# Four late modulation products moved to the start of the banded attention, a shorter set in the gated linear attention, and last stores issued by SyncE

## The diff under test

Of the 27 sets of modulation products, gla now works eight, at steps 0, 3, 4, 6, 7, 8, 9 and 10, with three weight buffers in place of two. The last four (the scale and the gate of layer 1's feed-forward) are loaded into free memory during the body's projections of layer 1 and worked at the start of swa, each in a PSUM bank of its own. The body's last four results are stored by SyncE; the stage no longer waits for its stores, and the loads of swa wait for them instead. ScalarE issues the seven key and value loads of the first group, SyncE the rest. In proj, the four small "low" products, which made two pairs in succession, stand between the query products, one at a time. In na the sets start one pair later and the second set's load goes ahead of the bias load.

The diff, cut to the changed lines ("..." marks what is left out):

```diff
@@ -91,7 +91,9 @@
...
 MOD_NA = 15
-MOD_GLA = len(MOD_REST) - MOD_NA
+MOD_GLA = 8
+MOD_LAST = 4 * KD
+MOD_SWA = len(MOD_REST) - MOD_NA - MOD_GLA
@@ -238,10 +240,14 @@
...
         scale = sb(f"{name}_scale", [P, P])
-        prob, pt = two("prob", [P, 896]), [sb(f"{name}_pt{r}", [P, 7 * P]) for r in range(4)]
+        prob = two("prob", [P, 896])
+        if banded:
+            q_sw, k_sw = two("q_sw", [P, CHUNKS, QT]), two("k_sw", [P, KT])
+            below = RING * D + 2 * KD * EDGED + 4 * CHUNKS * QT + 6 * KT + 2 * len(v_tiles) * VC + P + 2 * 896
+            sb(f"{name}_held", [P, LATE + KD * QTOK + REGION - below])
+        pt = [sb(f"{name}_pt{r}", [P, 7 * P]) for r in range(4)]
...
         if banded:
-            q_sw, k_sw = two("q_sw", [P, CHUNKS, QT]), two("k_sw", [P, KT])
@@ -295,6 +301,26 @@
...
         mod_rows = ps_y[:, 0:MOD_COLS]
+        mod_bank = [ps_s[1][:, 512:512 + MOD_COLS], ps_o[:, 0:MOD_COLS], ps_p[:, 0:MOD_COLS], ps_p[:, 512:512 + MOD_COLS]]
+        mod_part = [prob[n // 2][:, n % 2 * MOD_COLS:(n % 2 + 1) * MOD_COLS] for n in range(MOD_SWA)]
+        mod_derived, bank_zero = sem("mod_derived"), sem("bank_zero")
...
+        def rows_stored(eng, g):
+            for r in range(4):
+                eng.wait_ge(net.stored[r], 16 * net.stores[r])
+            for n in ((0, 2) if g < 2 else range(len(net.last_stored))):
+                eng.wait_ge(net.last_stored[n], 16)
...
+        def load_keys(eng, g):
+            r = g % 2
+            kr, vr = (net.proj1_d[b + g * HEAD:b + (g + 1) * HEAD, :] for b in (0, KV * HEAD))
+            kswap = kr.rearrange("(h two) t -> two h t", two=2)
+            for h in range(2):
+                eng.dma_start(k[r][halves[h], :], kr).then_inc(ld[r], 16)
+                for odd in range(2):
+                    eng.dma_start(k_sw[r][h * HALF + odd:(h + 1) * HALF:2, :], kswap[1 - odd]).then_inc(ld[r], 16)
+            eng.dma_start(vt[r][:], vr).then_inc(ld[r], 16)
@@ -354,6 +380,7 @@
...
                         sp.wait_ge(maxed, UG * (g - 1))
+                    rows_stored(sp, g)
@@ -364,13 +391,8 @@
...
                             inc(sp.dma_start(q_sw[r][odd::2], swap[1 - odd]))
-                        kr, vr = (d[b + g * HEAD:b + (g + 1) * HEAD, :] for d, b in ((k_d, 0), (v_d, KV * HEAD)))
-                        kswap = kr.rearrange("(h two) t -> two h t", two=2)
-                        for h in range(2):
-                            inc(sp.dma_start(k[r][halves[h], :], kr))
-                            for odd in range(2):
-                                inc(sp.dma_start(k_sw[r][h * HALF + odd:(h + 1) * HALF:2, :], kswap[1 - odd]))
-                        inc(sp.dma_start(vt[r][:], vr))
+                        if g:
+                            load_keys(sp, g)
@@ -406,6 +428,7 @@
...
                         sp.wait_ge(ld[r], 16 * N_LD)
+                    sp.wait_ge(net.x2_stored, 16)
@@ -488,6 +511,8 @@
...
                         pe.wait_ge(probs, u - 1)
+                    if u == 1:
+                        pe.wait_ge(mod_added, 1)
@@ -508,6 +533,8 @@
...
                         pe.wait_ge(pt_b, u)
+                    else:
+                        pe.wait_ge(mod_added, MOD_SWA)
@@ -541,7 +568,21 @@
...
 
+                def mod_product_at(n):
+                    pe.wait_ge(bank_zero, n + 1)
+                    mod_product(net, pe, mod_bank[n], net.late_mods[n]).then_inc(mod_product_s, 1)
...
+                def mod_turn_at(n):
+                    pe.wait_ge(mod_copied, n + 1)
+                    mod_turn(net, pe, mod_part[n], mod_bank[n]).then_inc(mod_turned, 1)
...
+                pe.wait_ge(net.late_mods_in, 16 * MOD_SWA)
+                mod_product_at(0)
+                for n in range(1, MOD_SWA):
+                    mod_product_at(n)
+                    mod_turn_at(n - 1)
                 values(0, 0)
+                mod_turn_at(MOD_SWA - 1)
@@ -617,7 +658,13 @@
...
                         act.activation(hi, x, ACT.Copy).then_inc(first_hi, 1)
+                rows_stored(act, 0)
+                load_keys(act, 0)
+                for n in range(MOD_SWA):
+                    act.wait_ge(mod_product_s, n + 1)
+                    act.activation(mod_part[n], mod_bank[n], ACT.Copy).then_inc(mod_copied, 1)
                 values(0)
+                act.wait_ge(mod_turned, MOD_SWA)
@@ -634,10 +681,21 @@
...
             def _(dve):
+                def mod_sum_at(n):
+                    dve.wait_ge(mod_turned, n + 1)
+                    mod_sum(net, dve, mod_bank[n], mod_at(MOD_NA + MOD_GLA + n)).then_inc(mod_added, 1)
...
                 if banded:
+                    for n in range(MOD_SWA):
+                        dve.memset(mod_bank[n], 0.0).then_inc(bank_zero, 1)
+                    for n in range(MOD_SWA - 1):
+                        mod_sum_at(n)
...
                     rotate(dve, 0)
+                    mod_sum_at(MOD_SWA - 1)
+                    dve.wait_ge(mod_added, MOD_SWA)
+                    mod_derive(net, dve, 1, MOD_LAST, 6 * KD, [(1, 1), (1, 2)], mod_derived, 0)
@@ -733,7 +791,7 @@
...
 HALF_TILES = TOK // P // 2
-P_JOBS = [("z", 0), ("key", 0), ("key", 1), ("query", 0), ("query", 1), ("na_query", 0)] + [("low", n) for n in (0, 2, 1, 3)] \
+P_JOBS = [("z", 0), ("key", 0), ("key", 1), ("low", 0), ("query", 0), ("low", 2), ("query", 1), ("low", 1), ("na_query", 0), ("low", 3)] \
@@ -1073,18 +1131,14 @@
...
                     if kind[j] == "low":
-                        if P_JOBS[j][1] < 2:
-                            evacuated(pe, 0)
-                            evacuated(pe, j - 1)
-                            pe.wait_ge(wa_in, 32)
-                            c = P_JOBS[j][1]
-                            for a in range(0, TOK, 512):
-                                z = min(a + 512, TOK)
-                                for d in range(2):
-                                    rows = slice(32 * d, 32 * d + RANK)
-                                    m = pe.matmul(ps[(j + d) % 2][:, a:z], wa[rows, c * P:(c + 1) * P], z_sb[rows, a:z], start=True, stop=True)
-                                    if z == TOK:
-                                        m.then_inc(mm, 1)
+                        d, c = divmod(P_JOBS[j][1], 2)
+                        evacuated(pe, 0)
+                        pe.wait_ge(wa_in, 32)
+                        rows = slice(32 * d, 32 * d + RANK)
+                        for a in range(0, TOK, 512):
+                            z = min(a + 512, TOK)
+                            m = pe.matmul(ps[j % 2][:, a:z], wa[rows, c * P:(c + 1) * P], z_sb[rows, a:z], start=True, stop=True)
+                        m.then_inc(mm, 1)
@@ -1441,7 +1495,7 @@
...
         N_LD, SPLITS = 2, 2
-        mod_pairs = [1 + (PAIRS - 2) * n // (MOD_NA - 1) for n in range(MOD_NA)]
+        mod_pairs = [2 + (PAIRS - 3) * n // (MOD_NA - 1) for n in range(MOD_NA)]
@@ -1490,8 +1544,8 @@
...
                 load_first_mod(0)
+                load_first_mod(1)
                 load_bias(1)
-                load_first_mod(1)
@@ -1760,7 +1814,8 @@
...
         att = [sb(f"{name}_att{n}", [P, 512])[:].rearrange("p (h c q) -> p h c q", h=2, c=PAIRS) for n in range(2)]
-        w_mod = [sb(f"{name}_w_mod{r}", [P, KD, MOD_COLS]) for r in range(2)]
+        MOD_SLOTS = 3
+        w_mod = [sb(f"{name}_w_mod{r}", [P, KD, MOD_COLS]) for r in range(MOD_SLOTS)]
@@ -1783,14 +1838,16 @@
...
              "ds_mm", "st", "st_pe", "o_mm", "o_ev", "o_sum", "sq", "ms", "rstd", "normed", "y_tr", "y_ev"))
-        mod_in = [sem(f"mod_in{r}") for r in range(2)]
+        mod_in = [sem(f"mod_in{r}") for r in range(MOD_SLOTS)]
...
         mod_bank = ps_t[0][:, 0:MOD_COLS]
-        w_of = lambda n: w_mod[(n - 1) % 2] if n else first_mod
+        w_of = lambda n: w_mod[(n - 1) % MOD_SLOTS] if n else first_mod
+        MOD_STEPS = (0, 3, 4, 6, 7, 8, 9, 10)
+        mods_at = lambda N: [n for n in range(MOD_GLA) if MOD_STEPS[n] == N]
...
             if n:
-                eng.wait_ge(mod_in[(n - 1) % 2], 16 * ((n - 1) // 2 + 1))
+                eng.wait_ge(mod_in[(n - 1) % MOD_SLOTS], 16 * ((n - 1) // MOD_SLOTS + 1))
@@ -1813,22 +1870,24 @@
...
                 def load_mod(n):
-                    mod_load(net, sp, w_of(n), *MOD_REST[MOD_NA + n]).then_inc(mod_in[(n - 1) % 2], 16)
+                    mod_load(net, sp, w_of(n), *MOD_REST[MOD_NA + n]).then_inc(mod_in[(n - 1) % MOD_SLOTS], 16)
...
                 load_v(NT, VT, outer_v, outer_v_in)
+                load(3, 1, ko[1], ko_in[1])
                 load_mod(1)
-                load(3, 1, ko[1], ko_in[1])
+                load(2, 1, kd[1], kd_in[1])
                 load_mod(2)
-                load(2, 1, kd[1], kd_in[1])
...
                 load(1, 1, kt[1], kt_in[1])
+                load_mod(3)
...
                     sp.wait_ge(net.na_stored[r], 16 * (NA_HEADS // 4))
+                sp.wait_ge(mod_product_s, 3)
@@ -1975,9 +2034,11 @@
...
```

(61 more changed lines are left out.)

## What the kernel has to compute

```python
def reference(x, c, ctx, c_ctx, w_mod, b_mod, ...):
    s_lat, s_ctx = jax.nn.silu(c), jax.nn.silu(c_ctx)
    for i in range(DEPTH):
        m_l = jnp.split((s_lat @ w_mod[i] + b_mod[i])[:, None, :], 6, axis=-1)
        m_c = jnp.split(s_ctx @ w_mod[i] + b_mod[i], 6, axis=-1)
        hl = modulate(rmsnorm(xl, g_mix_pre[i]), m_l[0], m_l[1])
        hc = modulate(rmsnorm(xc, g_mix_pre[i]), m_c[0], m_c[1])
        # layer 0: 8 neighbourhood heads || 4 gated linear attention heads
        # layer 1: sliding window attention, 16 heads, 4 key-value heads, a sink logit, rotary
        yc, yl = mixer(hc, hl)
        xl = xl + m_l[2] * rmsnorm(yl @ w_out[i], g_mix_post[i])
        hl = modulate(rmsnorm(xl, g_ffn_pre[i]), m_l[3], m_l[4])
        xl = xl + m_l[5] * rmsnorm(conv_ffn(hl, w_up[i], conv_w[i], conv_b[i], w_down[i]), g_ffn_post[i])
        # the same for the context stream, in layer 0 only
    return xl
```

## Baseline

| | before |
|---|---|
| median of 3 runs | 1545.65 us |
| the profiled execution | 1539.54 us |
| its span, slowest core (core 4) | 1537.7 us |
| spans of the 8 cores | 1524.2 to 1537.7 us |
| mean granted TensorE clock, core 4 | 0.942 |
| TensorE busy | 1348.9 us (88%) |
| VectorE / ScalarE / GpSimd busy | 753.6 / 579.3 / 274.2 us |
| HBM read, written | 216.88 MB, 24.16 MB |

### One profiled run, no edit

One profiled execution on the slowest core, in us unless ns is written; L12 is line 12 of the kernel. 1 busy time (PEld: TensorE's weight loads), 2 busy tenths in 40 slices (PEclk: granted clock), 3 DMA queues, 4 the chain that ended last, 5 costly groups with the idle time before them and its releaser, 6 DMA issues. The chain is left out here.

```text
span 1537.7 us, 25398 instructions; the slowest of 8 cores (1524.2 to 1537.7 us)
## 1 busy us (share of the span) xinstructions
PE 1348.9 (88%) x10308; PEld 1233.4 (80%) x10308; DVE 753.6 (49%) x1458; ACT 579.3 (38%) x1077; POOL 274.2 (18%) x313
## 2 busy tenths in 40 slices
PE   3797999998789888697799999999998895786998
PEld 2596999997466665497699999999998894576996
DVE  3814741123345445566765454456336651563447
ACT  3425230023345413254443343335433432342446
POOL 0001432201000002123320111011333132320110
PEclk9897999999999899898799999999998998798999
DMA  9421354565686798533232222226545445484782
GB/s 302 135 82 37 117 189 136 183 187 158 205 252 196 249 303 275 177 124 110 69 99 77 92 80 80 89 80 189 157 150 131 139 141 158 106 260 161 262 292 83
DMA packets 97572, 242.69 MB, mean 158 GB/s; under 512 B 7696, under 2 KB 45744, under 8 KB 97328
## 3 DMA queue, kind: packets, MB, share of 16 engines
q1 hardware_dynamic: 67536, 180.99, 37.7%
q10 hardware_dynamic: 22880, 34.08, 7.2%
q0 software_dynamic: 7040, 25.99, 5.1%
HBM read 216.88 MB, written 24.16 MB: 157 GB/s over the span
## 5 line engine op out<-in xcount | busy, mean ns | idle before, releaser
L2334 PE MATMUL body_ps<-body_region,body_w_hi 128*128 128x388 f32 (+1 forms) x2496 | 522.7, 315 | 19.1 <-DVE body_w_lo L2447 5.9
L2334 PEld LDWEIGHTS body_ps<-body_region,body_w_hi 128*128 128x128 f32 x2496 | 405.7, 192 | 23.2 <-ACT late L2421 5.6
L2334 PE MATMUL body_ps<-body_region,body_w_lo 128*128 128x388 f32 (+1 forms) x1248 | 344.7, 314 | 0.0
L2334 PEld LDWEIGHTS body_ps<-body_region,body_w_lo 128*128 128x128 f32 x1248 | 219.2, 192 | 0.0
L2447 DVE TENSOR_TENSOR body_w_lo<-late,body_w_hi 128x1024 fp32r<-128x1024 f32 (+1 forms) x124 | 151.2, 1222 | 97.4 <-ACT body_w_hi L2356 97.3
L1098 PEld LDWEIGHTS proj_ps<-proj_mem 128*128 128x128 f32 x1440 | 174.9, 194 | 3.9 <-ACT kv_rows L993 3.9
L1098 PE MATMUL proj_ps<-proj_mem 128*128 128x256 f32 x1440 | 175.1, 285 | 3.2 <-DVE kv_rows L1243 3.2
L2356 ACT ACTIVATE body_w_hi<-late 128x1024 fp32r<-128x1024 f32 (+1 forms) x124 | 127.4, 1028 | 88.7 <-PE body_ps L2334 71.9
L2561 DVE SCALAR_TENSOR_TENSOR y_rows<-body_ps,pcol,y_rows 128x387 f32<-128x387 f32 (+1 forms) x176 | 87.0, 545 | 136.2 <-ACT y_rows L2427 135.5
L1040 PE MATMUL proj_ps<-proj_mem 128*128 128x256 f32 (+2 forms) x696 | 115.3, 328 | 8.4 <-DVE proj_mem L1143 8.4
L1040 PEld LDWEIGHTS proj_ps<-proj_mem 128*128 128x128 f32 x696 | 108.1, 191 | 15.2 <-issue 8.6
(11 more groups left out here) (324 smaller groups left out, 1843.3 us busy)
## 6 DMA issues: line engine op xcount, KB each, us to landing
late<-in_w_up SPq DMA_DIRECT2D x52, 512.0 KB, 3.5
ring<-in_w_up SPq DMA_DIRECT2D x44, 512.0 KB, 5.0
na_w_mod<-in_w_mod ACTq DMA_DIRECT2D x12, 1536.0 KB, 10.9
late<-in_w_dn SPq DMA_DIRECT2D x32, 512.0 KB, 3.6
gla_w_mod<-in_w_mod ACTq DMA_DIRECT2D x9, 1536.0 KB, 13.8
proj_raw_mem<-in_w_p SPq DMA_DIRECT2D x25, 512.0 KB, 4.6
ring<-in_w_dn SPq DMA_DIRECT2D x22, 512.0 KB, 5.1
late<-in_w_o SPq DMA_DIRECT2D x16, 512.0 KB, 3.5
```

What stands on the lines that cost most here:

```text
L2334: m = pe.matmul(at(j, s), wt[n % CUTS][:, w], h[s][:, K, :], start=(K == 0 and i == 0), stop=(K == kt - 1 and i == 2))
```

## Expected

The prediction took the kernel to be bound by TensorE, with the change acting where it stands still. Gla -18, proj -10, border -5 and body +10 sum to -23 us, 1522.65 us; predicted 1522 us, range 1508 to 1538.

## Measured

Change in run time: -1.1%.

The changed kernel took 1534.32 us in the median of four runs (1523.39 to 1547.61), the kernel before 1542.58 us (four runs, 1537.9 to 1568.7). In two of the four runs of the changed kernel one die had a lower clock and took longer, which raises the median, and the ratio leaves such runs out. It is 0.989, with a 95% interval of 0.9853 to 0.9927: faster by about 17 us, clear of the noise and under 2%. The profiled execution took 1525.02 us against 1539.54 before (-14.5 us).

The account below looks back on a forecast made before the run.

Parts of the forecast that it names:

- the four places: Where TensorE's time was to change: gla -18 us, proj -10 us, border to swa -5 us, body +10 us.
- gla, forecast -18 us: In gla: four fewer sets take away 8.0 us of TensorE's work, and 10 of 13.7 us of waits go.
- The body, forecast +10 us: Body's end: 26 us of late transfers, about 5 us unseen before the queries, half the remainder hidden: +10 us.
- proj, forecast -10 us: In proj: waits of 4.70 and 3.25 us go as query products fill them, with some lower clock: -10 us.
- The border, forecast -5 us: Border to swa: loads some 6 us earlier by two issuers and no landing of stores; VectorE's sums first: -5 us.
- The strongest way to the other side: Body and border: transfers stall the weight ring 26 us, border stays, 3 us more there: about 1547 us.

Follow-up runs that it names:

- the five variants of it: Changed kernel with twelve gla sets (0.9912), those with eight loads (0.9904), eight at steps 0 to 7 (0.9989), one late transfer (0.9795), three behind the last weight block (0.9859).
- the two kernels without this part: The kernel before (1542.58 us), and the kernel before with only the four late transfers added, read by nobody (1560.46, 1562.39, 1586.68 and 1655.34 us).

## Review

### Why the prediction came out near, and which steps missed

The forecast was 1522 us, 23 us under the 1545.65 us of before, with a range of 1508 to 1538 us. The time was 1534.32 us, and the ratio of 0.989 (0.9853 to 0.9927) is a gain of about 17 us. The direction and the four places were right. Two terms, the body and proj, were mis-sized in the same direction, by 4.7 us each, and gla came out right in its sum for a wrong reason. That the whole missed by only 6 us is in part luck: na and the first part of the body gave 3.9 us that nobody forecast.

**The main cause.** The gain of about 17 us is a gain of 17.4 us in gla, the gated linear attention (120.3 to 102.9 us, median of eight cores), set against a loss of 14.7 us in the body's last stretch, the projections of layer 1 (34.5 to 49.2 us), with 5.3 us from proj, 5.2 us from the border between body and swa, and some 3 us from na beside them. The move of the four sets therefore nearly cancels itself: with all twelve sets back in gla and the rest of the change kept, the kernel took 0.9912 (0.9883 to 0.994) of before, level with the 0.989. So about 14 of the 17 us are those of the rest of the change. The loss in the body is the late weight transfers: with the four transfers alone added to the kernel before, the stretch took 49.8 us; with three of the four taken out of the changed kernel it took 37.0 us and the whole came to 0.9795 (0.975 to 0.9841) of before.

**gla, forecast -18 us: right in size, wrong in its parts.** That the size came out is luck. The forecast counted 8 us of TensorE's work for four sets and 10 us of waits, and gave the waits to the third buffer and to fewer transfers. With all twelve sets back and the third buffer kept, gla took 120.4 us and TensorE waited 8.1 to 10.8 us for weights, as before. With twelve sets and only eight loads it took 120.8 us. So neither the buffer nor the bytes of the last four sets did it alone. With the same eight sets at steps 0 to 7 it took 116.2 us: without the sets of the last four steps the stage is 4.2 us shorter, and 13.3 us more come when the eight are spread over the steps. Only this order was run. With twelve sets in the stage the queues are 0.98 to 1.01 busy at about 300 GB/s from 530 to 590 us (core 4), and with the eight at steps 0 to 7 they are as full until 570 us. There the fourth set came 19.5 us after its weights were issued and waited 6.9 us for them; spread out, it came 30.6 us after their issue and did not wait, though the queues were still 0.96 to 1.03 busy. What decided was the time from a set's issue to its step, and not how full the queues were. The late steps, in turn, wait for VectorE's state chain when they hold no set (6.9 us on core 1), so a set there costs less than its own time. Fewer sets gave the room to choose steps; twelve sets with two of them at one late step were not run.

**The body, forecast +10 us: too small, +14.7 measured.** The forecast took the four transfers, 6.3 MB, at 241 GB/s, 26 us, and hid more than half of them. Its 10 us are what the waits alone came to: on core 4 TensorE's idle time ahead of products in the stretch, waits for means included, rose from 7.8 us (2.10, 1.17, 0.95, 0.54 and 3.02) to 18.2 us (2.10, 1.25, 8.56, 2.85 and 3.46), by 10.4, where the stretch of that core grew by 16.6 us, from 34.5 to 51.1. The step that failed is that the sum put nothing for the clock behind the waits. From 1270 to 1290 us it stood at 1.00 before; in the changed kernel it stood at 0.50 from 1245 to 1255 and from 1260 to 1265 us. Two rows of 32 query products took 6.12 and 6.74 us in place of 3.82, 5.2 us more, and the products behind them ran at a mean clock of 0.73 for ten us. To put three of the transfers behind the last weight block of the body takes the body back to 36.9 us, but the border grows from 17.2 to 27.0 us: in a stretch where the queues have no room, moving bytes mostly changes who waits.

**proj, forecast -10 us: half of it, -5.3 measured.** The forecast counted the waits of 4.70 and 3.25 us ahead of the small products and behind them, and 2 us for the lower clock that came with them. These waits and one of 1.06 us went, 9.0 us on core 4. The step that failed is that nothing was set against them. Twelve small products of two directions in turn had taken 2.42 us at full clock; in the new order six of one direction take 2.41 us. Four such groups are 9.6 us, where the two old ones were 2.42 and, at half clock, 4.63 us: 2.6 us back. One query row of 48 products took 8.86 us at a mean clock of 0.81, where the row before it took 7.31 us at 1.00, 1.5 us more. 9.0 - 2.6 - 1.5 is 4.9 us, about what was measured. The clock behind the waits gave little back: the stage's next products had 0.50 for their first 4.5 us before, and 0.67 for their first 5.1 us in the changed kernel, though no idle time stood ahead of them: the 16-row products did. No run took this order back alone; these figures are read from core 4. The products of one direction read partitions 0 to 15, of the other 32 to 47. The Trainium skill, page "TensorE: Matmul & The Clock Gate", section "The mechanism", says that matmuls whose operands lie in different row groups of the array overlap, each starting a few ns behind the last. This trace agrees: as many products again cost 0.01 us in alternation. The alternating products also wrote two PSUM tiles in turn, and no run here separates the two.

**The border, forecast -5 us: -5.2 measured.** Two issuing engines and no landing of stores before the stage bring the first group's last input 13.2 us after the body's last product in place of 18.4. The four sets cost nothing there: without them the border was 18.9 us. They cost 1.3 us behind it, in swa itself (68.7 us, and 67.4 without them), for which the forecast had nothing. The Trainium skill, page "DMA: Bandwidth & Descriptors", section "Issuing engines are not separate DMA queues", says that issuing from several engines saves only the issue time. That fits: ScalarE's seven issues run from 1284.94 to 1289.55 us, 4.6 us that SyncE would otherwise have spent in a row. But there was more to gain. SyncE's first issue came 1.2 us after the body's last product in place of 6.6, since the stage no longer waited for its stores, and the last of the seven issues came 5.3 us after it in place of 14.2. Of these 8.8 us only 5.2 arrived, as that last load took 7.8 us from issue to landing in place of 4.2. How much of the 5.2 us is the second engine and how much the stores was not separated.

**na, not forecast: -2.7 us.** The second set's load goes out ahead of the bias, and the sets start one pair later. TensorE's waits for weights fell from 9.6 to 3.9 us on core 4. The cores differ by up to 11 us there, but the changed kernel (163.1 us) and the five variants of it lay at 162.0 to 164.7 us, under the 165.8 and 166.9 us of the two kernels without this part. That is shown only as a difference of medians.

**The strongest way to the other side** was a body that pays for all 26 us of transfer, and a border held where it was by ScalarE's copies. The body paid 14.7 us, and the border was 5.2 us shorter.

### What to carry to other kernels

When work with its own weights is moved out of a stage, look at the DMA share of the stage that takes it: four transfers of 1,536 KB put into a stretch already at 0.84 cost 14.7 us, and the kernel that left these sets where they were came out level. Where a set waits for its weights, compare the time from issue to landing with the time from issue to the step that needs them: eight sets spread over later steps made a stage 13.3 us shorter than the same eight at one per step. Price a wait of TensorE with the lower clock behind it. Before separating small products that alternate between row groups, read from the trace whether they overlap.

### What the hardware showed that was not expected

- Twelve products of 16 rows, alternating between partitions 0 to 15 and 32 to 47, took 2.42 us; six of one of the two took 2.41 us, both at a granted clock of 1.00.
- Behind a wait of 8.56 us the granted clock stood at its lower level, 0.50, from 1250 to 1255 us, and again from 1260 to 1265 us, though TensorE was busy 4.81 and 5.00 us of the five. A row of 32 equal products took 6.12 and 6.74 us there, and 3.82 us at 1.00.
- The clock also fell where TensorE had not stood still. In proj it was 0.56 from 111.1 to 115.0 us and 0.52 from 131.9 to 134.0 us, each time behind 2.41 us of products of 16 rows at 1.00 and with no idle time ahead; a row of 48 products took 8.86 us there, and 7.31 us at 1.00. Behind two other such groups, from 101.5 to 108.7 and from 122.2 to 129.5 us, it stayed at 1.00.
- With gla's eight sets at steps 0 to 7, a weight transfer of 1,536 KB took 26.4 us from its issue to the end of the wait for it, in a stretch in which the queues were 1.00 to 1.03 busy.
